# FOX attention: values as the stationary operand for two heads on two column halves, probabilities divided by their sum before the transposes

### Which function is being tuned?

```python
q, k, v, g, fz = jnp.split(proj, ...)            # q, k: RMS-normalised per head
F = jnp.cumsum(log_sigmoid(fz + b_f), axis=1)
...
s = jnp.einsum('bhqd,bhkd->bhqk', qb, k) * scale
s = s + (Fq[..., :, None] - F[..., None, :])
s = jnp.where(kpos[None, :] <= qpos[:, None], s, -jnp.inf)
p = jax.nn.softmax(s, axis=-1)
o = jnp.einsum('bhqk,bhkd->bhqd', p, v)
...
o = o * jax.nn.sigmoid(g)
return o @ w_out
```

### What does the change do?

The value product is turned round: a block of values (128 keys by 64 features) is the stationary operand, and 128 columns of `pT` stream through it. The output then has features on partitions: one head of a pair writes partitions 0 to 63, the other 64 to 127. The values of both units of a pair are computed together, after the second one's `pT` is there. `ot` is no longer transposed. Since queries are now on columns of the output, the division by the sum is made on the probabilities, one reciprocal and one scaling of a tile for each unit (`scaled`), before their transposes. Half a group (8 units) fills `ps[2]`; `half_out` copies it to `ot`, and `gated` reads the first half from there and the second from `ps[2]`.

```diff
             def transposes(s, u):
                 c = UNITS * s + u
-                pe.wait_ge(s_p, c + 1)
+                pe.wait_ge(s_n, c + 1)
...
-            def values(s, u):
-                f, i, b = unit(u)
-                pe.wait_ge(s_pt, UNITS * s + u + 1)
...
+            def values(s, pair):
+
+                f, i, _ = unit(2 * pair)
+                pe.wait_ge(s_pt, UNITS * s + 2 * pair + 2)
+                if pair == 0:
                     pe.wait_ge(fx_v, 2 * s + 2)
+                    if s:
+                        pe.wait_ge(fy_t, 2 * s)
+                elif pair == TT:
+                    pe.wait_ge(s_o, s + 1)
                 for t in range(i + 1):
-                    mm = PE.matmul(ps[2][:, o0:o0 + DH], cols(pT[:, u % 2, :], t),
-                                   vt[:, t, v0:v0 + DH], start=t == 0, stop=t == i, skip_group_check=True)
+                    for b in range(2):
+                        v0 = GW * (s % 2) + DH * (2 * f + b)
+                        mm = PE.matmul(ps[2][DH * b:DH * b + DH, P * i:P * i + P], vt[:, t, v0:v0 + DH],
+                                       cols(pT[:, b, :], t), start=t == 0, stop=t == i, skip_group_check=True)
                 mm.then_inc(s_pv, 1)
-
-            def turn_o(s, units_done):
...
-                for f in range(2):
-                    for t in range(TT):
-                        mm = PE.transpose(cols(ps[2 - f], t), cols(ot[:, t, :], f), ident[:, :])
-                    mm.then_inc(ot_tr, 1)
...
-                    if u >= 1:
-                        values(s, u - 1)
-                values(s, UNITS - 1)
-
-            w_out_begin(L + Q_OUT, y1, done, done + 4)
-            turn_o(GROUPS - 1, UNITS * GROUPS)
-            w_out_begin(L + Q_OUT, y1, done + 4, 4 * EARLY)
+                    if u % 2:
+                        values(s, u // 2)
+
+            w_out_begin(L + Q_OUT, y1, done, 4 * EARLY)
...
-            def heads_out(s, f):
...
-                V.reciprocal(over, den[:, c:c + 2 * TT]).then_inc(s_rd, 1)
...
+            def scaled(c):
+
+                u = c % UNITS
+                n = P * (unit(u)[1] + 1)
+                over = rst[:, 32 + u:33 + u]
+                dve.wait_ge(s_p, c + 1)
+                link(V.reciprocal(over, den[:, c:c + 1]))
+                V.tensor_scalar(prob[:, u % 2, 0:n], prob[:, u % 2, 0:n], over, None, ALU.mult).then_inc(s_n, 1)
+
+            def half_out(s):
+
+                dve.wait_ge(s_pv, UNITS // 2 * s + TT)
+                V.tensor_copy(ot[:, :], ps[2][:, :]).then_inc(s_o, 1)
 
             def gated(s):
+                dve.wait_ge(f_gate, s + 1)
+                dve.wait_ge(s_pv, UNITS // 2 * s + 2 * TT)
                 for f in range(2):
-                    dve.wait_ge(ot_tr, 2 * s + f + 1)
-                    dve.wait_ge(f_gate, s + 1)
-                    V.tensor_tensor((acc, sqb)[f][:, :], ps[2 - f][:, :], gs[:, f, :], ALU.mult).then_inc(fy_t, 1)
+                    V.tensor_tensor((acc, sqb)[f][:, :], (ot, ps[2])[f][:, :], gs[:, f, :], ALU.mult).then_inc(fy_t, 1)
...
+            scaled(0)
...
-                    if u == 2 * TT + 1:
-                        heads_out(s, 0)
-                    if s and u == 0:
-                        heads_out(s - 1, 1)
+                    if u % 2 == 0:
+                        scaled(c + 1)
                     turned(s, u)
                     if ahead:
                         biased(c + 2)
+                        scaled(c + 1)
...
+                    if u == 2 * TT:
+                        half_out(s)
```

More of the change, by code:

```diff
@@ L109, in build @@
         gs = sb("gs", [P, 2, T], F32, fox)
-        ot = sb("ot", [P, TT, GW], F32, fox)
+        ot = sb("ot", [P, T], F32, fox)
         prob = sb("prob", [P, 2, T], F32, fox)
@@ L162, in build @@
             sem(n) for n in ("f_var", "f_rst", "f_nrm", "f_tr", "f_te", "f_lo"))
-        s_pe, s_ns, s_p, s_tr, s_pt, s_pv, s_rd, s_o = (
-            sem(n) for n in ("s_pe", "s_ns", "s_p", "s_tr", "s_pt", "s_pv", "s_rd", "s_o"))
-        ot_tr = sem("ot_tr")
+        s_pe, s_ns, s_p, s_n, s_tr, s_pt, s_pv, s_o = (
+            sem(n) for n in ("s_pe", "s_ns", "s_p", "s_n", "s_tr", "s_pt", "s_pv", "s_o"))
         fy_t, fy_hi, fy_lo = (sem(n) for n in ("fy_t", "fy_hi", "fy_lo"))
@@ L1083, in transposes @@
                     pe.wait_ge(fx_v, 2)
-                if s and u == 1:
-                    pe.wait_ge(fy_t, 2 * s)
                 for t in range(unit(u)[1] + 1):
@@ L1088, in transposes @@
                 mm.then_inc(s_tr, 1)
-            def values(s, u):
-                f, i, b = unit(u)
-                pe.wait_ge(s_pt, UNITS * s + u + 1)
-                if u == 0:
+            def values(s, pair):
+                f, i, _ = unit(2 * pair)
+                pe.wait_ge(s_pt, UNITS * s + 2 * pair + 2)
+                if pair == 0:
                     pe.wait_ge(fx_v, 2 * s + 2)
[L1095 to L1099, removed]
+                    if s:
+                        pe.wait_ge(fy_t, 2 * s)
+                elif pair == TT:
+                    pe.wait_ge(s_o, s + 1)
                 for t in range(i + 1):
-                    mm = PE.matmul(ps[2][:, o0:o0 + DH], cols(pT[:, u % 2, :], t),
-                                   vt[:, t, v0:v0 + DH], start=t == 0, stop=t == i, skip_group_check=True)
+                    for b in range(2):
+                        v0 = GW * (s % 2) + DH * (2 * f + b)
+                        mm = PE.matmul(ps[2][DH * b:DH * b + DH, P * i:P * i + P], vt[:, t, v0:v0 + DH],
+                                       cols(pT[:, b, :], t), start=t == 0, stop=t == i, skip_group_check=True)
                 mm.then_inc(s_pv, 1)
-            def turn_o(s, units_done):
-                pe.wait_ge(s_o, 2 * s + 2)
-                pe.wait_ge(s_pt, units_done)
-                for f in range(2):
-                    for t in range(TT):
-                        mm = PE.transpose(cols(ps[2 - f], t), cols(ot[:, t, :], f), ident[:, :])
-                    mm.then_inc(ot_tr, 1)
             def token_half(n, bank, th, k):
@@ L1163, in between @@
                             turn(*turn_of(s, u))
-                    elif s and u == 0:
-                        def between():
-                            turn_o(s - 1, UNITS * s + 1)
                     if s == u == 0:
@@ L1564, in turned @@
                 if c >= 2:
-                    dve.wait_ge(s_pv, c - 1)
+                    dve.wait_ge(s_pv, c // 2)
                 V.tensor_copy(pT[:, u % 2, 0:n], ps[1][:, 0:n]).then_inc(s_pt, 1)
@@ L1574, in turned_low @@
                                        op1=ALU.subtract).then_inc(f_lo, 1)
-            def heads_out(s, f):
-                c = UNITS * s + 2 * TT * f
-                over = rst[:, 32 + 8 * f:40 + 8 * f]
-                dve.wait_ge(s_pv, c + 2 * TT)
-                V.reciprocal(over, den[:, c:c + 2 * TT]).then_inc(s_rd, 1)
[L1581 to L1589, removed]
+            def scaled(c):
[8 more added lines that the diff above has]
+                V.tensor_copy(ot[:, :], ps[2][:, :]).then_inc(s_o, 1)
             def gated(s):
+                dve.wait_ge(f_gate, s + 1)
+                dve.wait_ge(s_pv, UNITS // 2 * s + 2 * TT)
                 for f in range(2):
-                    dve.wait_ge(ot_tr, 2 * s + f + 1)
-                    dve.wait_ge(f_gate, s + 1)
-                    V.tensor_tensor((acc, sqb)[f][:, :], ps[2 - f][:, :], gs[:, f, :], ALU.mult).then_inc(fy_t, 1)
+                    V.tensor_tensor((acc, sqb)[f][:, :], (ot, ps[2])[f][:, :], gs[:, f, :], ALU.mult).then_inc(fy_t, 1)
             def y_lower(s):
@@ L1651, in _ @@
                         turned_low(*turn_of(s, u))
-            heads_out(GROUPS - 1, 1)
+                    if u == 2 * TT:
+                        half_out(s)
             gated(GROUPS - 1)
```

### What did one profiled run look like?

One profiled execution on the slowest core, in us unless ns is written; L12 is line 12 of the kernel. 1 busy time (PEld: TensorE's weight loads), 2 busy tenths in 40 slices (PEclk: granted clock), 3 DMA queues, 4 the chain that ended last, 5 costly groups with the idle time before them and its releaser, 6 DMA issues.

```text
span 1432.4 us, 21858 instructions
## 1 busy us (share of the span) xinstructions
PE 1382.6 (97%) x8152; PEld 1204.8 (84%) x8152; DVE 774.3 (54%) x1356; ACT 497.5 (35%) x766; POOL 165.7 (12%) x207
## 2 busy tenths in 40 slices
PE   2799999999999999999999999999999999999997
PEld 2688989888988888888899999998898888888887
DVE  7874757574586455664355545455566432344333
ACT  4423232313343212332236454545435321243220
POOL 8232424150000000000001101010000000000000
PEclk9899999999999999999999999999999999999998
DMA  9243433331265446562314221221123332323211
GB/s 378 96 176 120 144 118 119 118 104 60 74 230 182 175 176 229 184 217 81 109 60 145 63 89 61 94 68 53 53 89 103 90 101 88 102 89 94 97 59 59
DMA packets 47223, 169.95 MB, mean 119 GB/s; under 512 B 5024, under 2 KB 7200, under 8 KB 46384
## 3 DMA queue, kind: packets, MB, share of 16 engines
q1 hardware_dynamic: 46544, 164.73, 33.9%
q10 hardware_dynamic: 608, 4.23, 0.8%
HBM read 166.81 MB, written 2.13 MB: 118 GB/s over the span
## 4 chain that ended last, share of the span: by engine, by line
PE 90%; DVE 6%; ACT 2%; issue 1%; DMA 1%; POOL 0%; POOLq 0%; DVEq 0%; SPq 0%; ACTq 0%
PE bank L725 22%; PE bank L726 21%; PE bank L727 21%; PE bank L816 3%; PE bank L818 3%; PE bank L817 3%; PE bank L891 3%; PE bank L1101 2%; PE bank L1071 1%; PE bank L1087 1%; PE bank L910 1%; DVE modf L1294 1%; DVE wlo L1255 1%; DVE scr L1230 1%; PE bank L1124 1%
## 5 line engine op out<-in xcount | busy, mean ns | idle before, releaser
L350 ACT ACTIVATE whi<-raw 128x1024 fp32r<-128x1024 f32 x204 | 215.3, 1055 | 262.2 <-PE bank L727 252.2
L1255 DVE TENSOR_TENSOR wlo<-raw,whi 128x1024 fp32r<-128x1024 f32 x204 | 251.2, 1245 | 17.4 <-ACT whi L350 17.4
L668 POOL TENSOR_TENSOR rst<-ssq,mhalf 128x8 f32<-128x8 f32 (+2 forms) x29 | 42.3, 1469 | 1122.7 <-DVE ssq L1203 937.2
L1503 DVE TENSOR_TENSOR scr<-scr 128x512 f32<-128x512 f32 x64 | 44.3, 691 | 125.0 <-ACT scr L498 125.0
L725 PE MATMUL bank<-h1hi,whi 128*128 128x512 f32 (+1 forms) x288 | 107.3, 373 | 0.8 <-DVE h1lo L1235 0.7
L725 PE MATMUL bank<-h3hi,whi 128*128 128x512 f32 (+1 forms) x288 | 106.9, 371 | 0.8 <-DVE h3lo L1235 0.6
L726 PE MATMUL bank<-h1lo,whi 128*128 128x512 f32 (+1 forms) x288 | 107.3, 373 | 0.0
L725 PE MATMUL bank<-a1hi,whi 128*128 128x512 f32 (+1 forms) x288 | 106.6, 370 | 0.0
L726 PE MATMUL bank<-a1lo,whi 128*128 128x512 f32 (+1 forms) x288 | 106.5, 370 | 0.0
L727 PE MATMUL bank<-a1hi,wlo 128*128 128x512 f32 (+1 forms) x288 | 106.5, 370 | 0.0
L726 PE MATMUL bank<-h3lo,whi 128*128 128x512 f32 (+1 forms) x288 | 106.4, 369 | 0.0
(11 more groups left out here) (250 smaller groups left out, 3190.8 us busy)
## 6 DMA issues: line engine op xcount, KB each, us to landing
raw<-stream SPq DMA_DIRECT2D x208, 512.0 KB, 4.1
mring<-mod_rows SPq DMA_DIRECT2D x80, 512.0 KB, 3.5
modf<-mod_rows SPq DMA_DIRECT2D x8, 1024.0 KB, 18.1
fb<-negf ACTq DMA_DIRECT2D x4, 1024.0 KB, 6.0
x<-x_t SPq DMA_DIRECT2D x2, 1024.0 KB, 6.9
out_t<-x SPq DMA_DIRECT2D x8, 256.0 KB, 2.2
cb<-c_row SPq DMA_DIRECT2D x1, 512.0 KB, 4.0
wf<-w_forget SPq DMA_DIRECT2D x1, 512.0 KB, 4.3
```

Of the source, the lines that this page charges most:

```text
L350: S.activation(whi[:, j, :], raw[:, j, :], ACT.Copy).then_inc(w_hi, 1)
L668: G.tensor_tensor(rst[:, at:at + n], ssq[:, at:at + n], mhalf[:, 0:n], ALU.pow).then_inc(done, 1)
L1255: V.tensor_tensor(wlo[:, j, :], raw[:, j, :], whi[:, j, :].bitcast(F32), ALU.subtract).then_inc(w_lo, 1)
L1503: V.tensor_tensor(scr[j % 2][:, :], scr[j % 2][:, :], scr[j % 2][:, :], ALU.mult).then_inc(ff_sq, 1)
```

### What were the times without the change?

| | before |
|---|---|
| median of 3 runs | 1434.14 us (1430.69 to 1434.73) |
| profiled execution, own time | 1434.17 us |
| its span in the profile | 1432.4 us |
| mean granted TensorE clock | 0.99 of full speed |
| TensorE matmul busy | 1382.6 us (97%) |
| TensorE weight load busy | 1204.8 us (84%) |
| VectorE busy | 774.3 us (54%) |
| ScalarE busy | 497.5 us (35%) |
| value products (L1101) | from 782.9 to 1022.3 us of the span |

### What was expected?

The prediction took TensorE to bound the changed stage and summed 1434.1 - 3.8 - 19 + 3 + 5 = about 1419 us, range 1409 to 1435 us.

### Faster or slower?

About level: a run takes 0.29% less time than it did.

| | before | changed |
|---|---|---|
| median of 20 runs each | 1433.99 us (1429.63 to 1435.90) | 1429.68 us (1426.57 to 1434.31) |
| ratio to before | | 0.9971, 95% interval 0.9964 to 0.9979 |
| profiled execution, own time | 1434.17 us | 1429.77 us |
| its span | 1432.4 us | 1427.9 us |

The changed kernel is faster by about 4.2 us (0.29% of 1434), a little over a quarter of the 15 us that were forecast, and the time lies inside the range.

A forecast was written before the change was run, and what follows sets the result against it.

The forecast's parts named there:

- If column halves overlap likewise, a pair costs what one did: 19 us less: TensorE's 320 value instructions, 38 us at 0.12 us each: two heads on column halves overlap as scores do, saving 19 us.
- That the column halves would overlap: Value products on TensorE: two heads writing different column halves overlap, as paired scores on row halves seemed to.
- Perhaps 3 us given back where the array changes: TensorE, where the array changes between whole and halved: perhaps 3 us of the value products' saving is lost.
- 3.8 us for the transposes of `ot`: TensorE: removing the 32 transposes of `ot`, at 0.12 us each, saves 3.8 us.
- About 5 us of waits in the last group, none before: Scaling lengthens the chain before the transposes; hidden except in the last group, 0.5 to 1 us per long pair, about 5 us.
- 30 us of VectorE: VectorE: 64 added reciprocals and 64 scalings take 30 us in a stage of some 245 us, bearable on average.

### Why was the prediction wrong in size and right in direction?

The forecast was 1419 us: 3.8 us from the dropped transposes of `ot`, 19 us from overlapping value products, 3 us back for changes of the array's layout, 5 us back for waits behind the new scaling. Measured were 1429.68 us against 1433.99.

The main cause of the outcome: the turned value products do overlap on the two column halves, and that makes the kernel faster, but it is worth 10.5 us and not 19. With each product loading the 128 columns of both heads (outputs then mixed, all else as changed), the kernel took 1438.95 us, slower than before; 16 value instructions then held TensorE 1.78 us where the halves take 1.02 and the old form 1.74. Of some 14 us that values and the dropped transposes save, 7 are then spent on layout changes and waits, and some 2 us of the rest are lost to a lower granted clock.

The forecast took its pace from one block of eight value instructions in the last group of the kernel before. By the starts of TensorE's matmuls (start us, us, instruction) it reads:

```profile
1004.05 1.00 PE L1101 MATMUL bank<-vt,pT 128*128 128x64 f32 x8
1004.88 0.28 PE L1087 MATMUL bank<-ident,prob 128*128 128x128 f32 x1
```

- **The step that failed: "If column halves overlap likewise, a pair costs what one did: 19 us less".** The term was mis-sized at both ends. Its base, 38 us, came from one block of eight, 0.12 us an instruction times 320, and was read from the starts of weight loads, from 1003.81 us on, where the last matmul of the projection ahead only starts. By the starts of its own matmuls (the two lines above) the block takes 0.83 us, 0.104 an instruction. The timeline of all value products before gives 35.3 us, and 0.09 us in each of the 27 blocks that stood right ahead of scores (2.4 us) is the change to the scores' row halves, which remained; so 32.9 us could be gained on. And the new cost isn't half of the 38: blocks of 8, 12 and 16 instructions take 0.59, 0.81 and 1.02 us, which is 0.16 us for each block and 0.054 us an instruction. The 0.054 is half of the 0.111 us at full width, so the overlap itself is as forecast; the fixed part was not in the sum. Where nothing waits that is 5.58 us a group, 22.3 us in all. So the saving is 32.9 - 22.3 = about 10.5 us, 8.5 less than forecast: 5.1 by the base, 3.3 because the new form costs 22.3 us and not 19.
- **That the column halves would overlap: right.** The Trainium skill, TensorEngine Tiling (Array Packing), Theoretical Speedup, gives up to 2x for a dimension of at most 64. Here 1.78 against 1.02 us is 1.74x for the longest blocks. With the two heads issued one after the other instead of alternating, a block of 16 took 1.51 us and the kernel 1432.1 us, so the alternating order carries 0.49 of the 0.76 us between whole width and halves there, and 1.5 of 3.3 us a group.
- **"Perhaps 3 us given back where the array changes": low.** Going from whole to halved costs 0.09 us ahead of each block of values and about 0.05 us at the transpose behind it, 0.75 + 0.41 us a group, 4.6 us in four groups. Both were absent in the full-width kernel. A further 0.09 us at the end of each block, 2.9 us in all, is counted above in the fixed part of a block. The Trainium skill, TensorEngine Tiling (Array Packing), Key Properties, says that a change of tiling mode drains TensorE; the trace agrees in that each change costs time, 0.09 us.
- **3.8 us for the transposes of `ot`: near**, 0.82 us a group, 3.3 us.
- **About 5 us of waits in the last group, none before: right place, too large.** With the scaling left out the first three groups kept their 65.4 us each and the last fell from 41.2 us to 38.4: 2.8 us. The largest single wait, 1.5 us, stood behind two weight passes, 2.35 us together, ahead of the copy on VectorE; with them two units later the last group took 40.2 us. In one of two traces of the changed kernel TensorE also ran 3.4 us at the 1.2 GHz level inside this group, 1.5 us more.
- **"30 us of VectorE": near.** Reciprocals 10.3 us and scalings 24.8 us (7.8, 6.7, 5.7 and 4.6 for the four widths), 35 us; net of what it no longer does VectorE is 27.4 us busier.

The terms as measured: -3.3 - 10.5 + 4.6 + 2.8 = -6.4 us. The stage itself, from the second scores to the end of the last values, went from 243.0 to 237.5 us in the trace without half clock there and to 239.1 in the other, and 0.8 us more went with the last transposes of `ot` behind it: -6.3 and -4.8 us.

The timed difference is 4.2 us, 3.0 to 5.2 by the interval. What is missing goes with the granted clock. Between 384 and 1420 us the trace before has no stretch at the 1.2 GHz level, and each of the two traces of the changed kernel has one of 3.4 us: the first inside the last group, the second behind the stage, at 1058 us, where it costs about 1 us, so that its span is 5.2 us shorter than before and not 6.3. The timed runs agree. In one batch the ten runs of the changed kernel were granted 0.987 to 0.990 of full speed, mean 0.9887, and the fifteen of the kernel before 0.989 to 0.994, mean 0.9915. A straight line through each of the two sets gives 1.1 and 0.9 us for a thousandth, and at a common clock of 0.990 an estimate of 1434.6 and 1428.0 us: 6.6 us, about what the stage saves.

So the changed kernel did run at a lower mean clock than the kernel before, which took back some 2 to 3 us. Which part of the change brings this was not shown. With the two weight passes moved, and the long wait gone, the mean was 0.9900 in six runs of the same batch.

### What carries over to other kernels?

Price the new form of a small product by fixed cost a block plus rate, not by halving the old total; and take the old total from all its blocks, by the starts of the matmuls and not of the weight loads, less what stands in it but belongs to its neighbour. Work on half the array is dear to enter and leave, so it pays in long blocks: at 8 instructions a block took 0.59 us, at 16 only 1.02. A step added to a chain costs nothing where the bounding engine has filler between (65.4 us a group with and without scaling) and shows where the filler is short, so look there, and at what long work stands ahead of it in the same engine's order. Before reading a difference of a few us, compare the mean granted clock of the two sets of runs.

### What did the runs show of the hardware that was not expected?

Two column halves overlap further than direct neighbours in the instruction order: four instructions of one head followed by four of the other took 0.59 us, the same as alternating. With longer runs of one head the overlap shrank (1.51 against 1.02 us for 16). With a stationary block of 128 by 128, streaming 128 float32 columns took 0.111 us an instruction (1.78 / 16), streaming 64 took 0.109 (1.74 / 16): the streamed width hardly counted there. A VectorE reciprocal of one column took 161 ns. A stretch of 3.4 us at the 1.2 GHz level cost 1.5 us in the last group and about 1 us at 1058 us.
